# A four-layer streaming encoder on eight cores: one shared order of events replaced by an own order for each engine from a timed plan

### What does this kernel compute?

```python
h = rms_norm(x, norm_g)
z = h @ w_in                                  # 2048 -> 4864
a_val, a_glu, a_gate, bq, bk, bv, b_gate, cq, c_gate = split(z)
# A: Conformer convolution, 512 channels
u = a_val * sigmoid(a_glu)
c = causal_dwconv(concat(conv_left, u), conv_w, conv_b)      # width 31
c = silu(layer_norm(c, conv_ln_g, conv_ln_b)) @ w_pw + b_pw
y_a = c * silu(a_gate)
# B: 16 query heads x 64, 2 KV heads, 64-frame chunks reading chunks c-2..c
y_b = sink_attention(bq, bk, bv, bias, mask, sinks) * silu(b_gate)
# C: 4 heads x 128 into 256 memory tokens
mk, mv = split(rms_norm(mem, mem_norm_g) @ w_mem_kv)
y_c = softmax_attention(cq, mk, mv) * silu(c_gate)
x = x + concat(y_a, y_b, y_c) @ w_out
```

### What does the change do?

The one list is gone. `chart` describes about every event again, for each engine apart, with a duration, a rank, what it must come after, and the PSUM bank or buffer that it takes or frees. `Chart.run` plays this forward: the next event of an engine is the one that can begin first, the lower rank winning among those that are ready. What comes out is an order for each engine (`order[PE]` and so on), the bank of each PSUM tile out of one pool of eight with a limit for each class, and the turn of the `th` buffers. The engines then walk their own lists. Besides:

- tiles of `p` and `o` are split in quarters of four matmuls, and other work may stand between quarters; `o` sums its inputs in the order C, A, first half of B, second half of B, and waits for each part apart;
- in layer 0 the blocks 12 to 16 are cut into 6 or 7 tiles instead of 3 or 4, and run by columns, as the norm blocks come;
- waits on the attention's inputs name the tile that is read instead of the last tile;
- the band matrices (`CT`) are built on GpSimd instead of VectorE;
- the zero fills go from GpSimd to VectorE;
- the norm scaling of layer 0 is one pass, where before ScalarE multiplied 6 of 16 slices by g, VectorE 10, and VectorE then all by the row scale;
- the final scaling gives GpSimd one of four slices instead of two;
- the last layer's tiles are 448, 384 and 208 columns instead of 320, 384 and 336 (the 16 sample columns among the last);
- an engine that has already waited for a value of a semaphore doesn't wait for it again (`Seen`).

```diff
 def kv_tiles(l):
     if l == 0:
-        cuts = [0, 320, 576, 1088, W]
+        return pairs([0, 256, 384, 576, 832, 1088, W])
...
+    if l == 0 and m in EARLY:
+        return pairs([128, 256, 384, 576, 832, 1088, W])
...
+def mm(cols, n=1):
+    return n * (cols / 2400 + 0.0026)
+def on_act(cols, n=1):
+    return n * (0.075 + 0.00084 * cols)
+def on_dve(cols, n=1):
+    return n * (0.065 + 0.00104 * cols)
+BANKS_HELD = {"main": 5, "score": 3, "conv": 2, "side": 2}
+REACH = {PE: 0.23, ACT: 0.14, DVE: 0.16, POOL: 0.16}
+LATE = 1.0
+LATE_DMA = 2.0
...
+class Chart:
+    def add(self, eng, ev, took, rank, after=(), bank=None, frees=None, th=None, th_free=None, moves=None):
+        self.steps[eng, ev] = (took, rank, [a for a in after if a is not None], bank, frees, th, th_free, moves)
...
+            for e, keys in waiting.items():
+                pick = None
+                for key in keys:
+                    st = steps[key]
+                    s = max(free[e], ready[key])
...
+                    if st[3]:
+                        s = bank_time(st[3], s)
...
+                    if pick is None or (max(s, free[e]) < pick[0] - 1e-9) or (s <= pick[0] + 1e-9 and st[1] < pick[1]):
+                        pick = cand
+                if pick and (best is None or pick[0] < best[0]):
+                    best = pick
...
+            add(POOL, ("CT", l, gp), 3.3, (2, gp), aft)
+            aft = [(POOL, ("CT", l, gp), LATE), (SP, ("CR", l, gp // 4), LATE_DMA)] + ...
+            add(PE, ("CV", l, gp), mm(n, 10), (0, gp), aft, bank="conv")
...
-PSUM_OF = {"p": (0, 1, 2), "o": (0, 1, 2, 5, 6), "S": (3, 4), "MS": (3, 4), "VT": (5, 6), "VTs": (5, 6), "AV": (5, 6),
-           "MA": (5, 6), "mkv": (5, 6), "CV": (5, 6), "PW": (5, 6), "nb": (7,), "rs": (7,)}
...
-    plan, units = make_plan()
-    bank = bank_table(plan)
+    c, seq, units, final = chart()
+    order, bank, th_no, _, _ = c.run()
...
-            for ev in plan:
+            for ev in order[PE]:
...
-                        freed(e, ("p", l, 12, len(kv_tiles(l)) - 1))
-                        last = W if c == "s" else 64 * c + 64
-                        i = [n for n, (a, w_) in enumerate(out_tiles(l)) if a < last][-1]
-                        freed(e, ("p", l, 21, i))
+                        freed(e, ("p", l, 12, tile_at(l, 12, last_token(c))))
+                        for m in range(14, 22):
+                            freed(e, ("p", l, m, tile_at(l, m, last_token(c))))
...
+                elif kind == "CT":
...
+                    g.tensor_tensor(out=toe[gp % 2], in0=maskJ[:].rearrange("p (j h) -> p j h", j=16).unsqueeze(1).to_broadcast([128, 10, 16, 8]),
+                                    in1=w.unsqueeze(2).to_broadcast([128, 10, 16, 8]), op=ALU.mult).then_inc(toe_set, 1)
...
-                    e.tensor_tensor(out=dst, in0=s, in1=r.unsqueeze(1).to_broadcast([128, KC, n]), op=ALU.mult).then_inc(n_h, 1)
+                    for k in range(KC):
+                        g = par[0][:, 16 + k:17 + k] if mem else par[0][:, k:k + 1]
+                        x = dv.scalar_tensor_tensor(out=dst[:, k, :], in0=s[:, k, :], scalar=g, in1=r, op0=ALU.mult, op1=ALU.mult)
+                    x.then_inc(n_h, 1)
```

More of the change, by code:

```diff
@@ L271, in main_events, with early_events @@
             out += [("p", l, m, i) for m in batch]
[L272 to L284, removed]
+    return out + seq_o(l)
+def early_events():
+    ev = [(t0 + n, m, i) for m in EARLY for i, (t0, n) in enumerate(tiles_of(0, m))]
+    return [("p", 0, m, i) for end, m, i in sorted(ev)]
@@ L287, in unit_of, with seq_o @@
+def seq_o(l):
+    return [("o", l, m, i) for m in range(11) for i in range(3)] + [("o", l, m, i) for i in range(3) for m in range(11, 16)]
 def unit_of(ev):
     return {"p": "in", "mkv": "mkv", "o": "wo"}[ev[0]], ev[1], ev[2]
-def make_plan():
-    seq, start, end = [], {}, {}
-    now = 0.0
-    for l in range(L):
[L296 to L301, removed]
+def mm(cols, n=1):
+    return n * (cols / 2400 + 0.0026)
@@ new lines, in on_act, with half_of_conv, __init__, run @@
+def on_act(cols, n=1):
+    return n * (0.075 + 0.00084 * cols)
+def on_dve(cols, n=1):
+    return n * (0.065 + 0.00104 * cols)
+def half_of_conv(l, hf):
+    return 2 * ((conv_len(l) - 10) // 4) + 6 * hf
+BANKS_HELD = {"main": 5, "score": 3, "conv": 2, "side": 2}
[3 more added lines that the diff above has]
+class Chart:
+    def __init__(self):
+        self.steps = {}
+    def add(self, eng, ev, took, rank, after=(), bank=None, frees=None, th=None, th_free=None, moves=None):
+        self.steps[eng, ev] = (took, rank, [a for a in after if a is not None], bank, frees, th, th_free, moves)
+    def run(self):
+        steps = self.steps
+        left, users, ready = {}, {}, {}
+        for key, st in steps.items():
+            own = [a if len(a) == 2 else a[:2] for a in st[1 + 1]]
+            left[key] = len(own)
+            ready[key] = 0.0
+            for a in own:
+                users.setdefault(a, []).append(key)
+        lags = {key: {(a[0], a[1]): (a[2] if len(a) > 2 else 0.0) for a in st[2]} for key, st in steps.items()}
+        for a in users:
+            assert a in steps, (a, users[a][:2])
+        waiting = {e: [] for e in (PE, ACT, DVE, POOL, SP)}
+        for key, n in left.items():
+            if n == 0:
+                waiting[key[0]].append(key)
+        free = dict.fromkeys(waiting, 0.0)
+        order = {e: [] for e in waiting}
+        begun, ended = {}, {}
+        banks = [["", 0.0] for _ in range(8)]
+        holds = {}
+        used = [0] * 8
+        bank_of = {}
+        th_n, th_done, th_of = 0, {}, {}
+        pipe = 0.0
+        n_left = len(steps)
+        def bank_time(cls, t):
+            times = sorted({t} | {b[1] for b in banks if t < b[1] < 1e9})
+            for s in times:
+                busy = sum(1 for b in banks if b[0] == cls and b[1] > s)
+                if busy < BANKS_HELD[cls] and any(b[1] <= s for b in banks):
+                    return s
+            return 1e9
+        while n_left:
+            best = None
+            for e, keys in waiting.items():
[3 more added lines that the diff above has]
+                    s = max(free[e], ready[key])
+                    if pick is not None and s > pick[0] + 1e-9 and s > free[e] + 1e-9:
+                        continue
+                    if st[3]:
+                        s = bank_time(st[3], s)
+                    if st[5] and th_n >= 2:
+                        s = max(s, th_done.get(th_n - 2, 1e9))
+                    cand = (s, st[1], key)
+                    if pick is None or (max(s, free[e]) < pick[0] - 1e-9) or (s <= pick[0] + 1e-9 and st[1] < pick[1]):
+                        pick = cand
+                if pick and (best is None or pick[0] < best[0]):
+                    best = pick
+            s, _, key = best
+            assert s < 1e8, ("stuck", {e: ks[:6] for e, ks in waiting.items()}, banks)
+            e = key[0]
+            took, rank, after, bank, frees, th, th_free, moves = steps[key]
+            waiting[e].remove(key)
+            order[e].append(key[1])
+            begun[key] = s
+            end = s + took
+            free[e] = end
+            if bank:
+                open_ = [i for i in range(8) if banks[i][1] <= s]
+                i = min(open_, key=lambda i: banks[i][1])
+                banks[i] = [bank, 1e9]
+                name = bank_name(key[1])
+                holds[name] = i
+                bank_of[name] = (i, used[i])
+                used[i] += 1
+            if th:
+                th_of[key[1]] = th_n
+                th_n += 1
+            if moves:
+                size, fixed = moves
+                begin = max(end + fixed * 0.6, pipe)
+                pipe = begin + size
+                end = pipe + fixed * 0.4 + 0.3
+            ended[key] = end
+            if frees:
+                banks[holds[frees]][1] = end + 0.15
+            if th_free:
+                th_done[th_of[th_free]] = end + 0.15
+            n_left -= 1
+            for u in users.get(key, ()):
+                lag = lags[u][key]
+                if u[0] != e and not moves:
+                    lag += REACH[e]
+                ready[u] = max(ready[u], end + lag)
+                left[u] -= 1
+                if left[u] == 0:
+                    waiting[u[0]].append(u)
+        return order, bank_of, th_of, begun, ended
@@ L302, in make_plan, with bank_name, chart @@
+def bank_name(ev):
+    return ev[:-1] if ev[0] in ("p", "o") else ("LS", ev[1]) if ev[0] == "Sp" else ev
+def chart():
+    c = Chart()
+    add = c.add
+    seq, n_of = [], {}
+    for ev in early_events():
+        seq.append(ev)
+    for l in range(L):
+        seq += main_events(l)
     units = []
     for ev in seq:
-        if ev[0] != "nb" and unit_of(ev) not in units:
+        if unit_of(ev) not in units:
             units.append(unit_of(ev))
-    last = {unit_of(ev): ev for ev in seq if ev[0] != "nb"}
@@ new lines, in chart @@
```

(164 more changed lines are left out.)

1151 lines of the change are left out of this document (648 added, 503 removed).

### What does the profiler show before the change?

How to read it: one execution, slowest core, us unless ns; L and a number is a source line. 1 busy time by engine, 2 the same in 40 slices (tenths; PEclk the granted TensorE clock), 3 DMA queues, 4 the chain that set the end, 5 groups by cost and what they waited for, 6 DMA issues and landing times.

```text
span 2648.1 us, 47392 instructions; the slowest of 8 cores (2602.2 to 2648.1 us)
## 1 busy us (share of the span) xinstructions
PE 2305.2 (87%) x15104; PEld 1336.7 (50%) x15104; DVE 1259.8 (48%) x2955; ACT 1023.1 (39%) x2966; POOL 270.5 (10%) x430
## 2 busy tenths in 40 slices
PE   4887998789999878878999999897899878987896
PEld 3444544334445444544455555554455546654564
DVE  4422665553353226665534434665534423755435
ACT  5533444432332333443234244444234233443333
POOL 1000011000003000100000200110000300110003
PEclk9998999889999989999999999999999988998998
DMA  8548657534765675664387678675387677674464
GB/s 222 120 60 111 112 113 120 97 66 108 205 170 109 87 103 104 117 112 80 58 205 189 143 105 141 109 125 99 60 194 200 126 88 113 125 131 87 92 149 163
DMA packets 346288, 325.47 MB, mean 123 GB/s; under 512 B 234368, under 2 KB 294208, under 8 KB 343488
## 3 DMA queue, kind: packets, MB, share of 16 engines
q0 software_dynamic: 42080, 141.63, 33.9%
q1 hardware_dynamic: 303968, 180.82, 28.8%
HBM read 356.12 MB, written 61.81 MB: 158 GB/s over the span
## 4 chain that ended last, share of the span: by engine, by line
PE 60%; DVE 11%; DMA 11%; ACT 9%; issue 7%; SPq 1%; DVEq 0%; ACTq 0%; POOL 0%; POOLq 0%
PE ps L991 31%; PE ps L1158 10%; PE ps L1163 9%; DMA hx<-hx 6%; DMA ud<-za 2%; ACT hx L1257 2%; DVE hx L1560 2%; DVE negm L1539 2%; PE ps L1142 1%; DMA za<-ud 1%; PE ps L1117 1%; ACT th L1315 1%; PE ps L1005 1%; DVE gt L1457 1%; ACT th L1235 1%
## 5 line engine op out<-in xcount | busy, mean ns | idle before, releaser
L991 PE MATMUL ps<-hx,ring 128*128 128x512 bf16 (+9 forms) x7328 | 1371.1, 345 | 26.8 <-DVE hx L1396 16.6
L991 PEld LDWEIGHTS ps<-hx,ring 128*128 128x128 bf16 x7328 | 713.5, 100 | 592.9 <-issue 67.0
L1257 ACT ACTIVATE hx<-ps,negm 128x192 bf16<-128x192 f32 x608 | 249.7, 417 | 416.0 <-DVE negm L1539 415.7
L1158 PE MATMUL ps<-gy,ring 128*128 128x448 bf16 (+4 forms) x1536 | 306.0, 334 | 0.0
L1163 PE MATMUL ps<-gy,ring 128*128 128x512 bf16 (+6 forms) x1536 | 299.8, 337 | 1.8 <-DVE gt L1457 1.8
L1539 DVE TENSOR_REDUCE negm<-ps 128x2 f32<-128x386 f32 (+1 forms) x308 | 169.3, 553 | 215.1 <-PE ps L1058 214.5
L1656 DVE TENSOR_TENSOR za<-ps,za 128x512 f32<-128x512 f32 (+6 forms) x192 | 112.4, 585 | 304.1 <-PE ps L1163 300.3
L1158 PEld LDWEIGHTS ps<-gy,ring 128*128 128x128 bf16 x1536 | 147.7, 97 | 115.9
L1163 PEld LDWEIGHTS ps<-gy,ring 128*128 128x128 bf16 x1536 | 143.5, 97 | 116.5 <-issue 5.0
L1330 ACT ACTIVATE hx<-za,par 128x448 bf16<-128x448 f32 (+4 forms) x144 | 94.2, 654 | 275.9 <-DVE za L1656 275.9
L1235 ACT ACTIVATE th<-ps 128x512 f32<-128x512 f32 (+6 forms) x192 | 97.9, 510 | 245.9 <-PE ps L991 243.1
(11 more groups left out here) (184 smaller groups left out, 2409.4 us busy)
## 6 DMA issues: line engine op xcount, KB each, us to landing
ring<-w_in_r POOLq DMA_DIRECT2D x152, 512.0 KB, 7.1
ring<-w_out_r POOLq DMA_DIRECT2D x64, 512.0 KB, 6.2
ring<-w_mkv_r POOLq DMA_DIRECT2D x32, 512.0 KB, 8.0
xscr<-za SPq DMA_DIRECT2D x48, 256.0 KB, 2.7
xscr<-za SPq DMA_DIRECT2D x48, 232.0 KB, 6.1
za<-xb SPq DMA_DIRECT2D x8, 1024.0 KB, 12.5
za<-xscr SPq DMA_DIRECT2D x32, 256.0 KB, 6.0
za<-xscr SPq DMA_DIRECT2D x32, 232.0 KB, 5.1
```

Of the source, the lines that this page charges most:

```text
L991: mm = e.matmul(ps[:, 0:n], lhsT=wt[:, 128 * k:128 * k + 128], rhs=hT[:, k, t0:t0 + n], start=k == 0, stop=k == KC - 1)
L1158: e.matmul(ps[:, 0:nm], lhsT=w, rhs=y, start=False, stop=False)
L1257: x = e.activation(out=P[b][:, o:o + 192], in_=ps[:, 1 + 192 * kv:193 + 192 * kv], func=AF.Exp, bias=negm[b][:, q:q + 1], scale=1.0, accum ...
```

### How fast was the old version?

| what | value |
|---|---|
| measured time, median of 3 runs | 2645.77 us (2637.4 to 2748.09) |
| the profiled execution, span of its slowest core | 2648.1 us |
| spans of the 8 cores in it | 2602.2 to 2648.1 us |
| mean granted TensorE clock of the slowest core | 0.955 |
| TensorE matmuls busy | 2305.2 us (87%) |
| VectorE busy | 1259.8 us (48%) |
| ScalarE busy | 1023.1 us (39%) |
| GpSimd busy | 270.5 us (10%) |
| HBM over the span | 158 GB/s |
| chain that ended last | PE 60%, DVE 11%, DMA 11%, ACT 9%, issue 7% |

### What happened to the run time?

Faster: a run takes 6.9% less time than it did.

The changed kernel took 2480.84 us (median of 5 runs, 2454.82 to 2714.43) against 2647.72 us for the kernel before (2637.4 to 2748.09). The ratio is 0.931, with a 95% interval of 0.9231 to 0.9389. The medians hold runs in which some cores were slowed down on either side; the ratio leaves them out. The profiled execution of the changed kernel spans 2453.0 us (cores 2413.8 to 2453.0 us), with a mean granted clock of 0.972 on its slowest core, where it was 0.955.

The account below looks back on a forecast made before the run. TensorE was taken to bound the kernel, with matmuls busy 2305 of 2648 us and about 343 us idle. The savings summed to 165 to 170 us, giving 2480 us as likeliest, range 2400 to 2590.

Parts of the forecast that it names:

- The three large waits: TensorE's waits in pointwise projection (73.8 us), attention times value (73.6) and scores (33.0): half to two thirds removed, about 105 us.
- The step that failed: Attention times value waiting on the transposing DMA, 73.6 us: blamed on guessed offsets in one shared order, expected to shrink.
- The second step that failed: Band matrices on GpSimd: estimated 4.3 us each, 16 times a layer, 69 us, hidden if they run ahead.
- The relief of VectorE by 53 us: Band matrices leaving VectorE, 822 ns each there: its 53 us relief comes mostly off the path.
- The granted clock: TensorE's clock, core mean 0.955: fewer pauses should return some 15 us.
- The smaller waits: TensorE's waits at convolution operands, sums and layer ends: some 25 us removed.
- Start and end: First 66 us: 15 to 20 us saved by one norm pass and column order; last 48 us: about 5 us.
- The way to a slower kernel: Planned times miss real ones, stalling fixed orders; convolution at GpSimd's pace gives about 2745 us; 0.06 slower by over 2%.

### Why the prediction came out right, and where its steps missed

The forecast was 2480 us in a range of 2400 to 2590, 84% for faster by over 2%. The kernel took 2480.84 us, ratio 0.931. The way was right and the number nearly exact, but two of the steps below it were wrong; errors of opposite sign met in the sum, and that it came out to the microsecond is luck.

The main cause, outright: the engines' own orders, made by a plan with near durations, and the pooled PSUM banks. The orders with the old bank sets, whole tiles, VectorE's band matrices and layer 0's old tile sizes took 0.9577 of the time before, which is 4.2 of the 6.9 per cent; the one-pass norm, the smaller last tile and the waits that were dropped or made finer are in that figure and were not taken apart. Taking only the pool away from the changed kernel gave 0.960, so the pool is worth 2.9 per cent on top of the orders. These two and the 2.1 per cent that the move of the band matrices loses (below) come to 5.0; the rest, 1.9 per cent, is left to layer 0's tiles, the quarters (0.5 with no clear sign), to interplay and to the noise of each ratio, about 0.8 per cent. That the timing of the plan is what counts is shown by the run in which the plan took 0.3 of its own times for ScalarE, VectorE and GpSimd: 2718.52 us, ratio 1.0234 (1.0123 to 1.0345), slower than the kernel before with every other part of the change in place.

Point by point:

- The three large waits were to fall from 180 us by about 105. They fell by 90, but not as forecast. The pointwise projection's wait on VectorE fell from 73.8 to 9.9 us and the scores' wait for a bank from 33.0 to 2.3, both more than the half to two thirds that were given. With the orders and none of the pool, the quarters and the move to GpSimd, the whole idle time before the pointwise projection was 3.0 us, after 92.6; that wait was the order's. With the old bank sets put back alone the scores waited 66.2 us on ScalarE; that one was the banks', though part of it is the late transposing DMA, passed on through ScalarE.
- The step that failed: attention times value waiting on the transposing DMA was put down to guessed offsets like the others, and was to fall too. It went from 73.6 to 77.9 us. The DMA is late through traffic, and none of the orders tried made it quick: the wait stands where attention begins in a layer, while the weight ring refills with blocks of 512 KB. One transposing DMA took 24.88 us there, and when the loads of 12 of a layer's 62 weight blocks brought 64 of 2048 columns the wait was 7.1 us and the ratio 0.9012. One transposing DMA of 32.25 us was left even so; its cause is open. What the order and the banks do decide is which engine waits: with the old bank sets a DMA of 25.75 us made ScalarE wait, the scores waited for ScalarE, and attention times value did not wait at all; with the old sets, whole tiles, VectorE's band matrices and layer 0's old tiles together it waited 10.4 us, and the two kinds of scores 57.9 and 42.1. The kernel before could have warned: the releaser was a DMA, 13 waits made 73.6 us, and its chain of waits holds one transposing DMA for 23.90 us where the median from issue to landing was 5.4:

```profile
2143.29 23.90 DMA hx<-hx
```

- The second step that failed: band matrices on GpSimd were to be hidden, and so to cost nothing. The estimate of 4.3 us each was high (2.34 us measured), and no wait of TensorE stood on a matrix itself; yet the move cost about 56 us: the changed kernel with only the matrices back on VectorE took 2408.94 us, ratio 0.9099 against 0.931. The relief of VectorE by 53 us never came; its busy time rose from 1259.8 to 1303.9 us. Its scalings of bf16 data and its small additions in the softmaxes stand still while GpSimd runs a matrix (four scalings took 3.28 us instead of 1.1, beside a matrix of 2.34) and lose some 82 us in all, while its reductions from PSUM keep their time (552 ns after 553). The Trainium skill has this on its page "SBUF — State Buffer", section "SBUF: two separate sides": VectorE and GpSimd share one pair of SBUF ports; a GpSimd instruction, or a VectorE instruction in a two-port mode or with two inputs in SBUF, holds it from start to end, and the other engine blocks. The trace agrees: the loss is about one whole matrix, not a share of it.
- The granted clock was to give back about 15 us. It gave more: matmul busy time fell by 47 us with 208 more matmuls, at a mean clock of 0.972 after 0.955, which by my estimate is 40 us of 2305. Together with the smaller waits, this made up for the two misses. From 400 to 600 us the kernel before had 163.1 us of matmuls at a granted clock of 0.91, the changed one 194.7 us at 1.00: where TensorE paused less, the clock stayed at its upper level of 2.4 GHz.
- The smaller waits were given 25 us. The rest of the idle time, without the three large waits, fell by 58 us, of which 10 lie in the first 66 us and 2 at the end, in stretches that had terms of their own; the idle time before the convolution went from 25.9 to 6.1 us, before its sums from 11.7 to 2.2. With some 46 us left for it, this term was too small as well.
- Start and end: 15 to 20 us and 5 us were given. The first 66 us hold 10.3 us more of matmuls (37.07 after 26.74), with the DMA engines 0.92 busy, and the end stretch idles for 22.9 us instead of 25.2. Both terms are right in kind and too large.
- The way to a slower kernel was named as planned times that miss the real ones. It is real, as the run with 0.3 of the planned times shows (1.0234). The durations of the change are short too, but by far less: for 512 columns VectorE's residual additions took 690 ns, where the plan's formula gives 597, and ScalarE's activations 595, where it gives 505. The run does not say how much longer times would still gain.

### What carries over to other kernels?

When engines share one list of events with guessed offsets, give each its own order from a plan with durations that are near those of the trace, and pool the buffers that the plan hands out; check the durations, as a plan with 0.3 of its times was slower than the guessed offsets (ratio 1.0234, where the planned times gave 0.931). Before moving work to an idle GpSimd, look at what VectorE does at that time: here 53 us taken off VectorE came back as some 82 us of blocked scalings and additions, and the kernel was about 56 us faster without the move. A wait whose releaser is a DMA needs the traffic of its stretch looked at before an order is blamed, and a wait that vanishes may have moved to another engine.

### What did the runs show of the hardware?

- VectorE's scaling of 128x256 bf16 took 281 ns at the median and up to 5103 ns with GpSimd building band matrices, 510 ns at most with the matrices on VectorE. Additions of 128x8 float32 with both inputs in SBUF took 377 ns in the mean instead of 169; reductions from PSUM took 552 ns instead of 553.
- A transposing DMA that took 5.9 us from issue to landing at the median took 24.88 us beside five weight loads of 512 KB, while the DMA engines had a busy share of 0.93 to 1.44 and moved 60 to 136 GB/s. With most of the memory path's weight loads' bytes left out, the median was 4.1 us, and the longest from issue to landing still 32.2 us.
- A pause of TensorE of 10.9 us took its granted clock from 1.00 to 0.50; it stood at 0.50 for the 5 us around the restart and at 0.94 in the 5 us behind them.
